# Output products of three mixers as three rounded products

**Trace summary.** How to read it: one execution, slowest core, us unless ns; L and a number is a source line. 1 busy time by engine, 2 the same in 40 slices (tenths; PEclk the granted TensorE clock), 3 DMA queues, 4 the chain that set the end, 5 groups by cost and what they waited for, 6 DMA issues and landing times.

```text
span 3920.6 us, 41092 instructions
## 1 busy us (share of the span) xinstructions
PE 2998.6 (76%) x14720; PEld 2222.8 (57%) x14720; DVE 2708.7 (69%) x4748; ACT 1231.2 (31%) x1807; POOL 1050.8 (27%) x1133
## 2 busy tenths in 40 slices
PE   8999999999999999999999944443337964333335
PEld 7897888968887688888886731111114661111111
DVE  6655676666765667664664687778775588878786
ACT  5444444344442445444443321111111231111110
POOL 2000000000000000000000166666663056666665
PEclk9999999999999999999999977777769987777767
DMA  6634555535554445562563399999998179999998
GB/s 212 206 121 145 193 189 186 184 113 176 184 193 149 139 163 198 175 221 72 179 219 124 123 358 355 362 362 360 367 372 311 70 277 363 363 365 374 374 373 328
DMA packets 411559, 940.74 MB, mean 240 GB/s; under 512 B 24656, under 2 KB 207472, under 8 KB 411392
## 3 DMA queue, kind: packets, MB, share of 16 engines
q0 software_dynamic: 150800, 547.19, 37.0%
q1 hardware_dynamic: 259744, 390.09, 29.5%
q10 hardware_dynamic: 848, 1.31, 0.1%
HBM read 937.45 MB, written 1.05 MB: 239 GB/s over the span
## 4 chain that ended last, share of the span: by engine, by line
PE 56%; DVE 30%; issue 5%; another core or an unknown queue 4%; DMA 2%; POOL 1%; ACT 1%; DVEq 0%; SPq 0%; POOLq 0%; ACTq 0%
DVE wide_ring L2417 10%; PE pair L930 8%; PE pair L937 8%; DVE pair L2457 7%; PE pair L699 5%; PE pair L701 5%; PE pair L700 5%; PE pair L772 4%; PE pair L935 4%; PE pair L932 4%; PE pair L793 4%; DVE deep_ring L2417 3%; PE pair L780 1%; DVE wide_lo L1697 1%
## 5 line engine op out<-in xcount | busy, mean ns | idle before, releaser
L1333 PE MATMUL pair<-wide_ring,arena 128*128 128x512 f32 x816 | 449.8, 697 | 647.2 <-issue 334.6
L1697 DVE TENSOR_TENSOR wide_lo<-wide_ring,wide_hi 128x2048 fp32r<-128x2048 f32 x228 | 522.3, 2291 | 402.5 <-ACT wide_hi L1416 396.0
L1333 PEld LDWEIGHTS pair<-wide_ring,arena 128*128 128x128 f32 x816 | 170.5, 222 | 924.3 <-issue 857.5
L2569 POOL TENSOR_TENSOR small<-small,minus_half 128x2 f32<-128x2 f32 (+2 forms) x29 | 25.2, 869 | 2339.6 <-DVE small L1847 1687.1
L1416 ACT ACTIVATE wide_hi<-wide_ring 128x2048 fp32r<-128x2048 f32 x228 | 434.5, 1911 | 485.5 <-DMA wide_ring<-in_ffn_w_gate_up 287.8
L930 PE MATMUL pair<-x_both,wide_hi 128*128 128x512 f32 x1344 | 532.8, 396 | 0.9 <-DVE wide_lo L1697 0.6
L937 PE MATMUL pair<-x_both,wide_hi 128*128 128x512 f32 x1344 | 531.6, 396 | 0.0
L2417 DVE CUSTOM_DVE_ANT_0 wide_ring<-wide_ring,pair 128x1024 f32<-128x1024 f32 x408 | 490.0, 1209 | 25.7 <-issue 25.7
L2590 POOL DMA_INDIRECT wide_ring<-in_peer_v,pk_idx x408 | 390.9, 958 | 230.8 <-issue 102.2
L2590 POOL DMA_INDIRECT wide_ring<-in_peer_u,pk_idx x408 | 392.5, 962 | 164.1 <-issue 99.1
L935 PE MATMUL pair<-x_both,wide_lo 128*128 128x256 f32 x1344 | 374.1, 278 | 0.0
(11 more groups left out here) (349 smaller groups left out, 5824.5 us busy)
## 6 DMA issues: line engine op xcount, KB each, us to landing
wide_ring<-in_ffn_w_gate_up SPq DMA_DIRECT2D x176, 1024.0 KB, 9.5
deep_ring<-in_ffn_w_down SPq DMA_DIRECT2D x88, 1024.0 KB, 5.0
wide_ring<-in_sb_w_qkv SPq DMA_DIRECT2D x12, 2048.0 KB, 12.6
wide_ring<-in_w_in SPq DMA_DIRECT2D x12, 2048.0 KB, 9.8
wide_ring<-in_peer_w_q SPq DMA_DIRECT2D x8, 2048.0 KB, 13.7
wide_ring<-in_moba_w_qkv SPq DMA_DIRECT2D x6, 2048.0 KB, 12.3
deep_ring<-in_sb_w_o SPq DMA_DIRECT2D x8, 1024.0 KB, 7.5
deep_ring<-in_w_out SPq DMA_DIRECT2D x8, 1024.0 KB, 7.6
```

The costliest lines, as they stand in the source:

```text
L1333: ins = mm(acc[t][h][:, :], pk_diag[:, s % 2, k], row_at(ph, row)[:, h * 512:(h + 1) * 512], start=first, stop=last, skip_group_check=True)
L1697: V.tensor_tensor(wide_lo[:, split_at(ph, j)], half_panel(ph, wide_ring[:, slot], j), wide_hi[:, split_at(ph, j)].bitcast(F32), ALU.subtra ...
```

**Timings so far.**

| what | us |
|---|---|
| time, median of 3 runs (3930.03 to 3932.47) | 3932.24 |
| the profiled execution's own time | 3922.41 |
| its span | 3920.6 |
| PE busy over the span | 2998.6 (76%) |
| VectorE (DVE) busy | 2708.7 (69%) |
| ScalarE (ACT) busy | 1231.2 (31%) |
| first stick-breaking loop, 278.0 to 295.7: PE / DVE / ACT busy | 16.66 / 12.39 / 13.47 of 17.70 |
| the same, 295.7 to 334.4 (output panels 0 to 2 within) | 38.42 / 16.49 / 17.10 of 38.70 |
| the same, 334.4 to 342.0 | 6.41 / 2.52 / 3.69 of 7.60 |
| block attention's loop, 797 to 812 | 11.66 / 11.11 / 8.58 of 15.00 |
| the same, 812 to 849 (panels 0 to 2 within) | 34.70 / 23.18 / 14.80 of 37.00 |
| VectorE's copy of one head's mixed values (L1971), mean | 0.422 |
| FFN, three rounded products of a panel: 24 matmuls of 512 columns, from 438.62 to 444.07 | 5.45 |

**Task.**

```python
D_MODEL, SEQ, DEPTH, N_HEADS, HEAD_DIM = 1024, 256, 4, 16, 64

def first_block(x, ...):
    h = x
    for i in range(DEPTH):
        h = h + 0.5 * swiglu(rms_norm(h, norm_ffn1[i]), ffn1_w_gate_up[i], ffn1_w_down[i])
        hn = rms_norm(h, norm_mix[i])
        kind, j = i % N_MIXERS, i // N_MIXERS
        if kind == 0:
            mix = stick_breaking_attention(hn, sb_w_qkv[j], sb_w_o[j])
        elif kind == 1:
            mix = moba_attention(hn, moba_w_qkv[j], moba_w_o[j])
        else:
            mix = mla_attention(hn, mla_w_in[j], mla_q_norm[j], mla_w_uq[j],
                                mla_kv_norm[j], mla_w_ukv[j], mla_w_o[j])
        h = h + mix
        h = h + 0.5 * swiglu(rms_norm(h, norm_ffn2[i]), ffn2_w_gate_up[i], ffn2_w_down[i])
    return rms_norm(h, final_norm)
```

**Patch.** The output products of the three mixers become three rounded products each, as in the FFN. ScalarE rounds the mixed values of a head out of PSUM (`round_mixed`), and VectorE, which copied them before, now waits for that and writes the remainder. Each panel of `w_o` is rounded by ScalarE (`out_high`) and its remainder taken by VectorE in place (`out_low`): panels 0 and 1 during the projections (in latent attention panel 0 there, and panel 1 in iteration 7), panels 2 and 3 at iterations 12 or 13 and 17. In stick-breaking the pieces are now spread over the iterations as in the others. The rotation of block attention is done in two halves of 16 heads, as its buffer is smaller.

```diff
@@ -63,6 +63,7 @@
 NORMS = ("norm", "norm_split", "norm_final")
 MIXERS = ("sb", "moba", "mla", "mix2")
 ADDS = (*MIXERS, "ffn")
+SPLIT_OUT = ("sb", "moba", "mla")
 BY_TILE = [(0, 0), (0, 1), (1, 0), (1, 1)]
 BY_HALF = [(0, 0), (1, 0), (0, 1), (1, 1)]
 BURST = 16
...
@@ -219,6 +220,12 @@
 
 
         wide_ring = sb("wide_ring", [P, GSLOTS, KT, GCOLS])
+        with ExitStack() as rounded:
+            def rounded_view(name, shape):
+                return rounded.enter_context(nc.sbuf_tensor(name, shape, F32R))
+            deep_ring_lo = rounded_view("deep_ring_lo", [P, DSLOTS, DROWS // P, D])
+            rounded_view("beside_resid", [P, TT, D])
+            out_hi = [rounded_view(f"out_hi_{k}", [P, DROWS // P, D]) for k in range(2)]
         deep_ring = sb("deep_ring", [P, DSLOTS, DROWS // P, D])
         wide_rows = wide_ring[:].rearrange("p a b c -> p (a b c)").rearrange("p (n d) -> p n d", d=D)
         deep_rows = deep_ring[:].rearrange("p s c d -> p (s c) d")
@@ -268,11 +275,12 @@
 
         sb_qT, sb_kT = cut(0, KT, TOK), cut(2048, KT, TOK)
         sb_v = cut(4096, TT, D)
-        oT = cut(10240, KT, TOK)
+        mixed_hi = wide_lo[:, 0].rearrange("p k u m -> p (k u m)").rearrange("p (c t) -> p c t", c=KT)
+        sb_mixed = (mixed_hi, x_both[:, 4:8].rearrange("p k a t -> p (k a) t"))
+        soft_mixed = (mixed_hi, deep_hi[:].rearrange("p c n -> p (c n)").rearrange("p (c t) -> p c t", c=KT))
 
         mo_qk = cut(0, TT, 2 * D)
         mo_T = cut(6144, 2 * KT, TOK)
-        mo_oT = cut(10240, KT, TOK)
         mo_v = cut(4096, TT, D)
 
         ml_T = cut(0, HEADS, 4 * P)
...
@@ -787,9 +799,18 @@
 
             def deep_piece(ph, k, last, lhs, t, h):
 
-                await_deep(ph, k)
-                w = deep_ring[:, (ph.at.get("deep", 0) + k) % DSLOTS]
+                if ph.kind in SPLIT_OUT:
+                    pe.wait_ge(S["deep_lo"], ph.at["deep_lo"] + k + 1)
+                else:
+                    await_deep(ph, k)
+                w = deep_ring[:, out_slot(ph, k)]
                 for c in range(2):
+                    if ph.kind in SPLIT_OUT:
+                        ins = split_mm(acc[t][h][:, :],
+                                       [x[:, t * P:(t + 1) * P] for x in lhs(c)],
+                                       [x[:, c, h * 512:(h + 1) * 512] for x in (out_hi[k % 2], deep_ring_lo[:, out_slot(ph, k)])],
+                                       k == 0 and c == 0, last and c == 1)
+                        continue
                     ins = mm(acc[t][h][:, :], lhs(c)[:, t * P:(t + 1) * P],
                              w[:, c, h * 512:(h + 1) * 512],
                              start=k == 0 and c == 0,
@@ -978,7 +999,7 @@
                 down(FFN_STEPS - 1)
 
             def out_product(ph, k, src):
-                deep_product(ph, k, k == 3, lambda c: src[:, 2 * k + c, :])
+                deep_product(ph, k, k == 3, lambda c: [x[:, 2 * k + c, :] for x in src])
 
             def stick_breaking(ph):
                 split_products(ph)
@@ -1014,14 +1035,17 @@
                         keep_busy(bank[3], 3)
                     if i < HEADS and i % 2 == 0:
                         scores(i)
+                    if 7 <= i < HEADS + 3:
+                        k, piece = divmod(i - 7, 4)
+                        if piece == 0:
+                            pe.wait_ge(S["mixed_read"], seen(at.get("mixed_read", 0) + i - 3))
+                        deep_piece(ph, k, False, lambda c: [x[:, 2 * k + c, :] for x in sb_mixed], piece // 2, piece % 2)
                     if 0 <= i - 2 < HEADS:
                         tails(i - 2)
                     if 0 <= i - 3 < HEADS:
                         mix_values(ph, i - 3, sb_v, sb_w)
-                    if i >= 7 and (i - 7) % 4 == 0:
-
-                        pe.wait_ge(S["mixed_read"], seen(at.get("mixed_read", 0) + i - 3))
-                        out_product(ph, (i - 7) // 4, oT)
+                pe.wait_ge(S["mixed_read"], at.get("mixed_read", 0) + HEADS)
+                out_product(ph, 3, sb_mixed)
 
             def mix_values(ph, h, v, w):
 
@@ -1069,7 +1093,7 @@
                         k, piece = divmod(i - 7, 4)
                         if piece == 0:
                             pe.wait_ge(S["mixed_read"], seen(ph.at.get("mixed_read", 0) + i - 3))
-                        deep_piece(ph, k, False, lambda c: o[:, 2 * k + c, :], piece // 2, piece % 2)
+                        deep_piece(ph, k, False, lambda c: [x[:, 2 * k + c, :] for x in o], piece // 2, piece % 2)
                     if 0 <= i - 2 < HEADS:
                         turn_probs(ph, i - 2, i - 2, wide_b)
                     if 0 <= i - 3 < HEADS:
...
@@ -1393,6 +1417,8 @@
                 for s in range(1, len(panels(ph))):
                     wide_half(ph, s, 0)
                     wide_half(ph, s, 1)
+                    if s >= len(panels(ph)) - 2:
+                        out_high(ph, s - len(panels(ph)) + 2)
 
             def tables():
 
...
@@ -1484,12 +1510,29 @@
                         chain(A_(l, sb_z[:, i % 3], ACT.Abs))
                         chain(A_(l, l, ACT.Exp, scale=-1.0))
                         A_(l, l, ACT.Ln, bias=1.0).then_inc(S["log1p"], 1)
-                    if i >= 2:
+                    if 2 <= i < HEADS + 2:
                         h = i - 2
                         act.wait_ge(S["tail_read"], at.get("tail_read", 0) + h + 1)
                         act.wait_ge(S["mixed"], seen(at.get("mixed", 0) + h - 1))
                         A_(sb_w[:, h % 2], sb_arg[:, h % 2], ACT.Exp).then_inc(S["weights"], 1)
+                    if i >= 3:
+                        round_mixed(ph, i - 3, sb_mixed)
+                    if i in (13, 17):
+                        out_high(ph, 2 if i == 13 else 3)
                 first_half(ph)
+
+            def out_high(ph, k):
+
+                act.wait_ge(deep_in[out_slot(ph, k)], 16 * ((ph.at["deep"] + k) // DSLOTS + 1))
+                act.wait_ge(S["deep"], ph.at["deep"] + max(k - 1, 0))
+                A_(out_hi[k % 2][:], deep_ring[:, out_slot(ph, k)], ACT.Copy).then_inc(S["deep_hi"], 1)
+
+            def round_mixed(ph, h, o):
+
+                act.wait_ge(S["mixed"], ph.at.get("mixed", 0) + h + 1)
+                p0 = HD * (h % 2)
+                A_(o[0][p0:p0 + HD, h // 2], work[3][p0:p0 + HD, (h % 2) * TOK:(h % 2 + 1) * TOK],
+                   ACT.Copy).then_inc(S["mixed_hi"], 1)
 
             def first_half(ph):
 
@@ -1514,13 +1557,19 @@
                 A_(core_c[:, h % 2], work[2][:, 0:TRI], ACT.Copy).then_inc(S["weights"], 1)
 
             def softmax_heads(ph):
-                for i in range(HEADS + 2):
+                for i in range(HEADS + 3):
                     if i < HEADS:
 
                         act.wait_ge(S["probs_T"], seen(ph.at.get("probs_T", 0) + i - 3))
                         soft_exp(ph, i, wide_b)
-                    if i >= 2:
+                    if 2 <= i < HEADS + 2:
                         move_probs(ph, i - 2)
+                    if i >= 3:
+                        round_mixed(ph, i - 3, soft_mixed)
+                    if i == 7 and ph.kind == "mla":
+                        out_high(ph, 1)
+                    if i in (12, 17):
+                        out_high(ph, 2 if i == 12 else 3)
                 first_half(ph)
 
             def block_attention(ph):
@@ -1536,6 +1585,7 @@
                     act.wait_ge(S["wide"], ph.at["wide"] + t + 1)
                     A_(ml_q[:, j].rearrange("p h d -> p (h d)")[:, (k - 2) * 512:(k - 1) * 512],
                        work[MLA_BANK["wide", t]][:, 0:512], ACT.Copy).then_inc(S["wide_read"], 1)
+                out_high(ph, 0)
                 move_turned(act, ph, range(4, 20), move, "moved_even")
                 softmax_heads(ph)
 
@@ -1739,11 +1789,16 @@
                         if ph.kind == "moba" and k == 4:
                             dve.wait_ge(S["wide_read"], ph.at["wide_read"] + 8)
                             x = mo_qk[:, j].rearrange("p (h d) -> p h d", d=HD)[:, :, 0:16]
-                            ins = rotate(x, j, 8, FREQ_AT[0], xn[:, 0])
+                            chain(rotate(x[:, 0:HEADS], j, 8, FREQ_AT[0], rms_junk))
+                            ins = rotate(x[:, HEADS:], j, 8, FREQ_AT[0], rms_junk)
                             if j == 0:
                                 chain(ins)
                             else:
                                 ins.then_inc(S["rotated"], 1)
+                        if (k, j) == (n_panels - 2, 1):
+                            out_low(ph, 0)
+                        if (k, j) == (n_panels - 1, 0):
+                            out_low(ph, 1)
 
             def tables():
 
@@ -1964,12 +2019,20 @@
                     wide_half(phases[ph.n + 2], 0, 0)
                 add_deep(ph, FFN_STEPS, small[:, 56:58])
 
+            def out_low(ph, k):
+
+                dve.wait_ge(S["deep_hi"], ph.at["deep_hi"] + k + 1)
+                slot = out_slot(ph, k)
```

(33 more changed lines are left out.)

**Estimate beforehand.** Serial ScalarE-VectorE head loops, no longer PE, set the pace: +7 us twice, +6, +10 and 1 per phase for later loads, about +34, less overlap 30. Predicted 3962 us, range 3938 to 3985; slower 0.79.

**After the run.** The kernel now needs 1.3% more time.

With the change the kernel takes 3980.92 us (median of 6 runs, 3978.12 to 3991.97) beside 3930.27 us for the kernel before in the same session (6 runs, 3926.73 to 3932.47). The ratio is 1.0133, with a 95% interval of 1.012 to 1.0147: 50.7 us slower. The profiled execution's span is 3985.8 us.

The account below looks back on a forecast made before the run.

Parts of the forecast that it names:

- serial ring: Head loops of the mixers: each head becomes one serial loop, about 3.65 us in stick-breaking, about 3.7 with softmax.
- splitting panel 2 inside the loop: Later iterations of the head loops: splitting output panel 2 there adds 3.8 us in stick-breaking, 2.6 in block attention.
- Its sum for the loops: Four head loops: +7 us for each stick-breaking phase, +6 for block attention, +10 for latent attention.
- late loads: Panel 3 of the output weights, each phase: later loads, as the deep ring has two slots, add 1 us.
- some overlap: Whole sum: about +34 us is lowered to 30 us for overlap, not said where.
- the term of stick-breaking: Each stick-breaking phase: +5.6 us for early heads, +2 for later iterations, 0.9 back at the last product: +7.
- 2 less 0.9: Stick-breaking, each phase: twelve later iterations and the drain add 2 us; the last product gives back 0.9.
- strongest counter-case: Mixers' output panels: handovers overlap across heads, PE stays the limit, sixteen panels give 1.4 us each; 3910 us; faster 0.13.

**Why the prediction was right, and where it fell short.**

The prediction said slower, 3962 us in a range of 3938 to 3985; measured were 3980.92 us beside 3930.27 before. The main cause of the 50.7 us is that the change put work of ScalarE and then of VectorE, one waiting for the other, into the program order of the head loops of the three mixers: the rounding of each head's mixed values, and the splits of the last two panels of the output weights. The four loops take 289.94 us where they took 239.36. With VectorE rounding the mixed values itself they take 30.2 us less. With the late splits left out, and the products of these panels made from other weights, they take 31.1 less. With both edits they take 231.45 us, under the kernel before, and the whole kernel's ratio to it is 0.9977 (0.9968 to 0.9987). Of the 50.6 us in the loops, 17.0 are the price of TensorE's (PE's) clock, which falls to half around the waits that both bring.

- The prediction said that each head becomes a serial ring of mask, ScalarE's work, rounding, remainder and next mask. That was right. It put the ring at 3.65 to 3.7 us a head, and it is 3.4 to 3.5, from 2.2 before in most heads of stick-breaking. The rounding takes 0.38 us and the remainder 0.43 (said: 0.4 and 0.43).
- It said that splitting panel 2 inside the loop adds 3.8 us in stick-breaking. The masks of heads 13 and 14 are 7.08 us apart, and 3.42 with the late splits left out: 3.7 us. In block attention it adds 2.2 us (5.67 against 3.43), where 2.6 were said.
- Its sum for the loops, 7, 6, 10 and 7 us, came out a little low at full clock, and what it added for late loads cost nothing. Where PE was given matmuls without effect in its waits, so that its clock didn't fall, the loops are 8.0, 6.5, 11.1 and 8.0 us longer than before (69.90, 64.60, 68.56 and 69.88 against 61.91, 58.10, 57.45 and 61.90). That is 33.6 us against 30. The prediction had 1 us more in each loop for later loads of panel 3, and took 4 off again for "some overlap", without saying which. But panel 3 landed 9 to 14 us before ScalarE began to round it, in all four loops; in the first, it landed at 333.0 us and its rounding began at 346.67. So that the 34 of the sum lies near 33.6 is luck.
- Inside the term of stick-breaking two errors cancel in part. Between the masks of heads 3 and 7 it loses 4.3 us (9.5 us before, 13.8 after), not 5.6. Behind them it loses 3.7 us at full clock, where 2 less 0.9 were said: the masks behind heads 7, 8, 11 and 12 follow after 4.5, 4.1, 4.5 and 4.1 us, not after one turn of the ring. PE begins a panel at heads 7 and 11, and its wait for a remainder ahead of that, 2.4 us at the first, wasn't in the sum; that this wait is the cause isn't shown apart.
- The step that failed is that the sum had no term for PE's clock. It priced every matmul at full clock, and PE's waits at nothing, as PE no longer set the pace. But around waits of 1.8 to 5 us the granted clock is 0.50 in twelve stretches, 54 us in all, and PE's own work is then slower: matmuls of 512 columns start 0.43 us apart instead of 0.23. Kept busy, PE stays at 1.00 and the loops take 17.0 us less, 272.94 in place of 289.94. Without this term the forecast of 30 us more was 20.7 short of the 50.7 measured, and it lay in its range for the range's width. The two stick-breaking layers show the same without an edit. With the same instructions, layer 3 has 14.4 us at half clock inside its loop and takes 75.58 us, and layer 0 has 7.0 and takes 72.04: 7.4 us more at half clock, 3.5 us more time.
- The prediction's strongest counter-case was that rounded products save 1.4 us in each of sixteen panels, 22 us. By the trace of the kernel before it is 7.03 less 5.45 us, 1.6 a panel. The saving is there but doesn't show in this order. With VectorE rounding and the late splits left out, the loops are 7.9 us shorter than before. The Trainium skill, "FP8 and Floating Point Precision", "TensorE Precision Notes", counts four passes for a true float32 product. The trace agrees: the sixteen records of a float32 panel of eight matmuls took 7.03 us, where an estimate from the page's count, 8 x 4 x 512 columns at 2.4 GHz, gives 6.8. The 24 rounded matmuls of a panel take 5.45 us, near three quarters.

The costs of the ring and of the late splits aren't independent of the clock. The 30.2 and the 31.1 us each hold a part of the 17.0, as half clock shrinks from 54 us to 34 and to 14; how much of each wasn't measured apart.

**What to carry to other kernels.**

When an engine that is idle two thirds of the time takes over a small step, look at where it stands in both engines' program order: a step handed from ScalarE to VectorE and waited for at the end of each iteration joins two pipelines into one ring, and the ring's length, not either engine's busy time, becomes the period: here 3.5 us in place of 2.2. Write out that ring with the durations of the kernel before; here this gave 30 us for the four loops, and 33.6 were measured at full clock. Then ask how long PE waits at each place, and add the price of half clock behind it, which here was 17 us, a third of the loss.

**What the runs showed of the hardware that was not expected.**

- The same wait was followed by either clock. With the late panels left whole, PE waited 2.41 us before the first output piece of the first loop, and the granted clock went to 0.50 behind it. In the kernel after, the same wait in the same place left it at 1.00 in layer 0 and not in layer 3. So the same instructions cost 4.49 us there in one layer and 5.72 in the other, from one mask to the next. The lines are the wait in layer 3, and the windows of 3.4 us behind it in layer 0 and in layer 3, all of the kernel after:

```profile
1866.90 0.50 PE L711 MATMUL pair<-out_hi,wide_lo 128*128 128x512 f32 x1 [2.41 <-DVE x_both L2035]
...
301.20:304.60 3.40, 3.40 (x28) 2.92 (x27) 1.25 (x3) 1.66 (x4) 0.00 (x0) 1.00 0.00 0
1868.40:1871.80 3.40, 3.40 (x17) 3.17 (x17) 0.55 (x1) 1.42 (x4) 0.00 (x0) 0.51 0.00 0
```

- 36 matmul records that add products with zeros, 4.18 us in a wait that was 5.04 us without them, kept the clock at 1.00 as the kernel's own matmuls do. PE then still waited 1.02 us.
